# A second home for the down weights, weight loads issued place by place, and three groups of steps moved within one decoder layer

## What was changed

The down weights get a second set of four places: the experts use the two sets in turn. The first experts' 16 loads are no longer issued in one go behind the output projection, but one by one behind the step that frees each place (`gate_ps` counts the gate steps on TensorE, `br_ps` the branch steps, `x1_ps` the output projection). The places of the merge weights are also refilled behind `gate_ps` rather than `br_ps`. Of the 15 selection rounds ahead of the head loop 8 stay, and 7 go into the loop as 14 half rounds. In the loop a memory head's maximum is read straight from its bank, ScalarE takes the exponential from there too, and `norm(i)` comes ahead of `scale(i + 1)`. The level masks are made during the values of the cached sequences, and two of the eight value units are fetched through ScalarE's queue.

```diff
-        gfin = area(M0 + 12368, 1024)
+        gfin = area(M0 + 13136, 1024)
+        down_at = (tuple((KD + j) * 2048 for j in range(DN)), (HT0, Z0 + 3136, Z0 + 5184, OT0))
...
-        EARLY_ROUNDS = 15
+        EARLY_ROUNDS, EXTRA_ROUNDS = 8, 7
+        ACT_UNITS = (18, 21)
...
-                        sp.wait_ge(S("br_ps"), KD * nth + (4 if first else KD))
+                        if old[0] == "g":
+                            sp.wait_ge(S("gate_ps"), KD * nth + (4 if old[-1] == "0" else KD))
+                        else:
+                            sp.wait_ge(S("br_ps"), KD * nth + KD)
...
-            sp.wait_ge(S("x1_ps"), KD)
-            sp.wait_ge(S("pool_stored"), 16 * 7)
...
-                load_gate_up(v0, 0)
-                load_down(v0, 0)
+                sp.wait_ge(S("gate_ps"), 24)
+                up_chunk(v0, 0, 5)
+                down_chunk(v0, 1, 1, 0)
+                sp.wait_ge(*after("xrT_ps", KD))
+                down_chunk(v0, 1, 1, 1)
+                sp.wait_ge(S("pool_stored"), 16 * 7)
+                down_chunk(v0, 0, 0, 1)
+                down_chunk(v0, 0, 0, 2)
+                sp.wait_ge(S("merge_step"), 17)
+                down_chunk(v0, 1, 1, 2)
+                sp.wait_ge(S("br_ps"), 24)
+                for j in (2, 3, 4):
+                    up_chunk(v0, 0, j)
+                sp.wait_ge(S("x1_ps"), 4)
+                for j in (6, 7):
+                    up_chunk(v0, 0, j)
+                sp.wait_ge(S("x1_ps"), KD)
+                expert_biases(v0, 0)
+                for j in (0, 1):
+                    up_chunk(v0, 0, j)
+                down_chunk(v0, 0, 0, 0)
+                down_chunk(v0, 0, 0, 3)
+                down_chunk(v0, 1, 1, 3)
                 sp.wait_ge(*after("passes_known", 1))
                 sp.reg_load(passes, npass[0:1, 0:1])
                 load_gate_up(v0 + 1, 1)
-                with sp.Fori(0, NE - 2) as e:
-                    v = sp.snap(q * NE + e)
-                    e1, e2 = sp.snap(e + 1), sp.snap(e + 2)
-                    load_gate_up(v + 2, e2)
-                    load_down(v + 1, e1)
-                load_down(v0 + (NE - 1), NE - 1)
+                with sp.Fori(0, NE // 2 - 2) as e2:
+                    for u in range(2):
+                        v, e = sp.snap(q * NE + e2 * 2 + (u + 2)), sp.snap(e2 * 2 + (u + 2))
+                        load_gate_up(v, e)
+                        load_down(v, e, u)
+                for u in range(2):
+                    load_gate_up(v0 + (NE - 2 + u), NE - 2 + u)
+                for u in range(2):
+                    load_down(v0 + (NE - 2 + u), NE - 2 + u, u)
...
             for u, (kind, b) in enumerate(units):
+                if u in ACT_UNITS:
+                    continue
...
+            def load_pages(u, some):
+                kind, b = units[u]
+                if some[0] == 0:
+                    wait_unit_used(act, u - 3)
+                for j in some:
+                    page = act.value_load(ptab[0:1, b * NPAGES + j:b * NPAGES + j + 1], min_val=0, max_val=NPOOL - 1)
+                    act.dma_start(kvbuf[u % 3][:, j * 256:(j + 1) * 256],
+                                  cache_v[0, bass.DynSlice(page, 1)].rearrange("o p h d -> (o p) (h d)")).then_inc(S("act_unit_loaded"), 16)
...
+            load_pages(18, range(0, 4))
             sample_values_out(0)
+            load_pages(18, range(4, 8))
...
+                if b in (2, 3):
+                    load_pages(21, range(4 * (b - 2), 4 * (b - 2) + 4))
...
                 if kind == "mem":
-                    signal(ve.tensor_scalar(smx[:, i % 2, :], src, -P ** -0.5, None, ALU.mult), "att_scaled")
+                    if i >= 2:
+                        ve.wait_ge(S("att_exp"), i - 1)
+                    signal(ve.tensor_reduce(nmx[:, i % 2:i % 2 + 1], src, AX, ALU.max, negate=True), "att_nmax")
+                    return
...
             scale(0)
             for i in range(len(heads_it)):
-                if i + 1 < len(heads_it):
-                    scale(i + 1)
...
                 norm(i)
-                if i % 2 == 0:
-                    link(ve.max(top8[0:8, :], sc8[0:8, :]))
-                else:
-                    link(ve.match_replace(sc8[0:8, :], top8[0:8, :], sc8[0:8, :], TAKEN))
+                if i + 1 < len(heads_it):
+                    scale(i + 1)
+                half_round()
                 ptout(i)
...
+                if i % 2 == 1 and i // 2 < EXTRA_ROUNDS:
+                    half_round()
+                    half_round()
...
             for b in range(NS):
                 if b:
                     qk_norm(b - 1)
                 merge(b)
+                if b == 4:
+                    level_masks()
```

More of the change, by code:

```diff
@@ L168, in program @@
         eps = sb("eps", 1)
-        xc_i, ec_i, lv_i, slot_i = (area(Z0 + 8192 + 64 * i, 64).bitcast(I32) for i in range(4))
+        xc_i, ec_i, lv_i, slot_i = (area(Z0 + 2560 + 64 * i, 64).bitcast(I32) for i in range(4))
         ptab = sb("ptab", 64, I32)
@@ L289, in program @@
         Sg = area(M0 + 8768, 3, SLOTS)
-        Sw = area(M0 + 8960, 3, P)
-        SwT = area(M0 + 9344, 3 * P)
-        brow = area(M0 + 9728, FF)
+        Sw = area(Z0 + 7680, 3, P)
+        SwT = area(Z0 + 8064, 3 * P)
+        brow = area(Z0, FF)
         sq = area(M0 + 5184, 2, NT)
         yout = area(M0, 3, 1024)
-        gfin = area(M0 + 12368, 1024)
-        assert M0 + 13392 <= Z0, (M0 + 13392, Z0)
+        gfin = area(M0 + 13136, 1024)
+        assert M0 + 14160 <= Z0 and M0 + 8960 <= HT0
+        assert HT0 + 2048 <= OT0 and OT0 + 2048 <= M0 + 13136 and Z0 + 5184 + 2048 <= PROB0
+        down_at = (tuple((KD + j) * 2048 for j in range(DN)), (HT0, Z0 + 3136, Z0 + 5184, OT0))
         bdn = area(Z0 + 10540, 256)
@@ L361, in wait_unit @@
             per = 16 * NPAGES
-            got = sum(32 if units[m][0][0] == "m" else per for m in range(n % 3, n + 1, 3))
+            if n in ACT_UNITS:
+                eng.wait_ge(S("act_unit_loaded"), per * (ACT_UNITS.index(n) + 1))
+                return
+            got = sum(32 if units[m][0][0] == "m" else per for m in range(n % 3, n + 1, 3) if m not in ACT_UNITS)
             eng.wait_ge(S(f"kv{n % 3}_loaded"), got)
@@ L385, in program @@
                    [("dsa", a, h) for a in range(2) for h in range(8)]
+        NMEM = 8
         def width(it):
@@ L434, in _ @@
                     else:
-                        first = old[0] == "g" and old[-1] == "0"
                         nth = MERGE_ORDER.index(int(old[1] if old[0] == "g" else old[2]))
-                        sp.wait_ge(S("br_ps"), KD * nth + (4 if first else KD))
+                        if old[0] == "g":
+                            sp.wait_ge(S("gate_ps"), KD * nth + (4 if old[-1] == "0" else KD))
+                        else:
+                            sp.wait_ge(S("br_ps"), KD * nth + KD)
                 done = S(f"slot{i % RING_SLOTS}_loaded")
@@ L452, in _, with up_chunk, expert_biases @@
                     sp.dma_start(piece_view(name), src).then_inc(done, 16)
[L455 to L459, removed]
+            def up_chunk(v, e, j):
+                sp.wait_ge(S("gu_free"), v * KD + (j + 1))
+                sp.dma_start(ring[:, j, :], w_gate_up[0, bass.DynSlice(e, 1), j * P:(j + 1) * P, :]
+                             .rearrange("o p n -> (o p) n")).then_inc(S(f"up{j}_loaded"), 16)
+            def expert_biases(v, e):
                 sp.wait_ge(S("bias_ps"), v + 1)
@@ L463, in load_gate_up, with down_chunk, load_down @@
                         .then_inc(S("brow_loaded"), 16)
-            def load_down(v, e):
-                for j in range(DN):
[L467 to L471, removed]
-            sp.wait_ge(S("x1_ps"), KD)
-            sp.wait_ge(S("pool_stored"), 16 * 7)
+            def load_gate_up(v, e):
+                for j in range(KD):
+                    up_chunk(v, e, j)
+                expert_biases(v, e)
+            def down_chunk(free, e, home, j):
+                sp.wait_ge(S("dn_free"), free * DN + (j + 1))
+                r0 = j * 2 * P
+                sp.dma_start(area(down_at[home][j], 2, D),
+                             w_down[0, bass.DynSlice(e, 1), r0:r0 + 2 * P, :]
+                             .rearrange("o (c p) n -> p (o c) n", p=P)).then_inc(S(f"down{home}{j}_loaded"), 16)
+            def load_down(v, e, home):
+                for j in range(DN):
+                    down_chunk(v - 1, e, home, j)
             sp.sem_inc(S("gu_free"), KD)
@@ L560, in _ @@
             select(seq32t[0:32, :], ALU.is_ge, 3, [[4, 8]], -1, 0.0)
-            link(pool.iota(xc_i[:, :], pattern=[[1, 64]], base=0, channel_multiplier=0))
-            link(pool.iota(slot_i[:, :], pattern=[[1, 64]], base=0, channel_multiplier=0))
-            link(pool.iota(ec_i[:, :], pattern=[[0, 64]], base=0, channel_multiplier=1))
             pool.sem_inc(S("consts_ready"), 1)
@@ L582, in _ @@
```

(79 more changed lines are left out.)

## The program it belongs to

```python
(g_qkv, g_z, g_b, g_a, d_q, d_k, d_v, i_q, i_k, i_w, m_q, gates) = in_proj(xp, norm_attn[l], w_in[l])
o_g, conv_new, ssm_new = gdn_branch(...)          # gated delta rule, chunks of 64
o_d = dsa_prompt(...)                             # attends to the best scored keys only
o_m = mem_attend(m_q, mk, mv)                     # softmax over 256 memory rows, 4 heads of 128
xp = merge_out(xp, o_g, o_d, o_m, gates, w_branch[l], w_out[l])
xp = xp + moe(rms_norm(xp, norm_ffn[l]), ...)     # top 4 of 32 experts

def dsa_sample(...):                              # 8 sequences, 1024 cached positions in 8 pages each
    sc = index_scores(qi, ki_all, wi)             # one score per position, L = 1025
    _, idx = lax.top_k(sc, n_sel)                 # n_sel = 256
    ...                                           # attention over the chosen cached keys and values

def expert(args):
    xe, e = args
    gu = xe @ w_gu[e] + b_gu[e]
    gate, up = jnp.split(gu, 2, axis=-1)
    gate = jnp.minimum(gate, SWIGLU_LIMIT)
    up = jnp.clip(up, -SWIGLU_LIMIT, SWIGLU_LIMIT)
    glu = gate * jax.nn.sigmoid(SWIGLU_ALPHA * gate)
    return ((up + 1.0) * glu) @ w_dn[e] + b_dn[e]
```

## Baseline

| what | value |
|---|---|
| time, median of 3 | 1644.64 us (1643.57 to 1645.7) |
| the profiled execution: time | 1644.36 us |
| the profiled execution: span | 1642.7 us |
| TensorE (PE) busy | 1502.3 us, 91% |
| VectorE (DVE) busy | 552.9 us, 34% |
| ScalarE (ACT) busy | 233.5 us, 14% |
| GpSimd (POOL) busy | 137.1 us, 8% |
| moved by DMA | 483.66 MB, mean 294 GB/s |

### Its profile

The page is one execution under the profiler, slowest core; times in us unless marked ns, Lnnn a source line. Parts: engine busy times, 40 slices in busy tenths (PEclk is TensorE's granted clock), DMA queues, the critical chain, the costliest instruction groups (busy, mean ns, idle before and its releaser), DMA issues.

```text
span 1642.7 us, 24248 instructions
## 1 busy us (share of the span) xinstructions
PE 1502.3 (91%) x8890; PEld 728.8 (44%) x8890; DVE 552.9 (34%) x1200; ACT 233.5 (14%) x498; POOL 137.1 (8%) x255
## 2 busy tenths in 40 slices
PE   4996999979897889899999999999999999999997
PEld 3664666557686668233333333332332333233233
DVE  2288766602633333222222222221221222222123
ACT  2112443300110012101010100100100100101002
POOL 5200341341210000000000000000000000000000
PEclk9998999999999779899999999999999999999999
DMA  8533444465102122999999999999999999999994
GB/s 269 205 117 130 155 154 154 142 166 160 52 3 104 45 69 79 419 417 419 416 419 417 416 419 417 418 419 416 419 419 416 419 418 416 419 417 418 418 416 169
DMA packets 111179, 483.66 MB, mean 294 GB/s; under 512 B 16038, under 2 KB 17678, under 8 KB 78345
## 3 DMA queue, kind: packets, MB, share of 16 engines
q1 hardware_dynamic: 97744, 450.58, 68.5%
q0 software_dynamic: 10816, 30.39, 6.1%
q10 hardware_dynamic: 2560, 1.92, 0.4%
HBM read 478.86 MB, written 4.08 MB: 294 GB/s over the span
## 4 chain that ended last, share of the span: by engine, by line
PE 45%; SPq 20%; DMA 18%; DVE 10%; issue 5%; ACT 1%; POOLq 1%; ACTq 0%; POOL 0%; DVEq 0%
PE bank L961 41%; DMA arena<-in_w_gate_up_dram 15%; SPq L469 11%; SPq L458 7%; PE bank L964 3%; SPq L462 2%; DMA arena<-in_w_down_dram 2%; DVE arena L1863 1%; DVE top L1862 1%; POOLq L579 1%; DVE arena L1936 1%; DMA arena<-in_cache_v_dram 1%; DVE arena L1823 0%; DVE arena L1913 0%; POOL arena L580 0%
## 5 line engine op out<-in xcount | busy, mean ns | idle before, releaser
L961 PE MATMUL bank<-arena 128*64 128x512 f32 (+12 forms) x7622 | 1359.7, 456 | 83.8 <-DMA arena<-in_w_gate_up_dram 26.0
L961 PEld LDWEIGHTS bank<-arena 128*64 128x64 f32 (+7 forms) x7622 | 612.7, 153 | 742.0 <-issue 487.3
L2309 DVE TENSOR_TENSOR arena<-arena,bank 128x528 f32<-128x528 f32 x132 | 84.1, 699 | 339.1 <-PE bank L961 339.1
L964 PE MATMUL bank<-ident,arena 128*128 128x128 f32 (+6 forms) x824 | 137.9, 291 | 41.8 <-DVE svT L1774 16.8
L964 PEld LDWEIGHTS bank<-ident,arena 128*128 128x128 f32 (+6 forms) x824 | 93.6, 144 | 145.7 <-issue 94.4
L916 ACT ACTIVATE arena<-bank 128x512 f32<-128x512 f32 x33 | 19.7, 597 | 599.4 <-PE bank L961 599.4
L2295 DVE TENSOR_SCALAR arena<-bank 128x512 f32<-128x512 f32 x32 | 22.1, 692 | 198.8 <-PE bank L961 198.8
L2290 DVE COPY arena<-bank 128x264 f32<-128x264 f32 x32 | 13.9, 433 | 162.7 <-PE bank L964 162.7
L933 ACT ACTIVATE arena<-bank 128x512 f32<-128x512 f32 x32 | 19.1, 597 | 208.6 <-PE bank L961 208.6
L580 POOL DMA_DIRECT2D arena<-in_cache_k_dram x64 | 34.5, 540 | 55.4 <-issue 55.4
L580 POOL DMA_DIRECT2D arena<-in_cache_v_dram x64 | 34.5, 540 | 48.5 <-issue 45.8
(11 more groups left out here) (319 smaller groups left out, 583.2 us busy)
## 6 DMA issues: line engine op xcount, KB each, us to landing
arena<-in_w_gate_up_dram SPq DMA_DIRECT2D x256, 1024.0 KB, 20.6
arena<-in_w_down_dram SPq DMA_DIRECT2D x128, 1024.0 KB, 24.8
arena<-in_w_in_dram SPq DMA_DIRECT2D x12, 2048.0 KB, 8.5
arena<-in_cache_k_dram POOLq DMA_DIRECT2D x64, 128.0 KB, 2.3
arena<-in_cache_v_dram POOLq DMA_DIRECT2D x64, 128.0 KB, 2.3
arena<-in_w_mem_kv_dram SPq DMA_DIRECT2D x2, 2048.0 KB, 9.8
arena<-in_cache_mem_k_dram POOLq DMA_DIRECT2D x8, 512.0 KB, 8.9
arena<-in_w_branch_dram SPq DMA_DIRECT2D x2, 2048.0 KB, 10.0
```

The lines of the kernel that those rows point to most:

```text
L961: return pe.matmul(out, lhsT, rhs, start=start, stop=stop, **kw)
L964: return pe.transpose(out, in_, ident[0:m, 0:m])
L2309: ve.tensor_tensor(at, at, both(SPREAD_AT[c]), ALU.add).then_inc(S("y_added"), 1)
```

## Timing with the edit

Faster: a run takes 0.53% less time than it did.

| | before | after |
|---|---|---|
| time, median of 7 runs each | 1644.64 us | 1636.9 us (1631.28 to 1637.98) |
| ratio | | 0.9947, 95% interval 0.9932 to 0.9961 |
| the profiled execution: time, span | 1644.36, 1642.7 us | 1632.67, 1630.6 us |

The kernel is about 8 us faster, where 38 were forecast.

A forecast was written before the change was run, and what follows sets the result against it. The prediction took the weight stream (30.1 us per expert) to bound the experts, 60% of the span, and TensorE to set the pace ahead of them. 1644.6 - 24 - 14 gave about 1606 us, range 1592 to 1620.

The forecast's parts named there:

- 24 us among the experts: In the experts: gain from early weights, less waits for freed places, plus the removed stream pause at the end; about 24 us.
- 14 ahead of them: Ahead of the experts: two stretches of TensorE idling shortened, moving the experts' start forward by about 14 us.
- each early 1 MB place: At the first expert's start: 16 places full instead of some 6.6, 9.4 more at 2.51 us each, worth 23.6 us.
- The waits for free places at the start: First experts: stream waits about 2 us for the first freed place, 3 us more while TensorE paces the first two.
- The pause of the stream at the end: Last down weights: the old stream paused 4 to 6 us for places; the second home removes most, 5 us.
- TensorE's own pace: In the experts: TensorE needs about 28.4 us for one expert, against 30.1 us for streaming its weights.
- The rival named in the prediction: TensorE binds the experts, losing the 24 us; half rounds cost 17 us, early holes return 9: 1653 us; no chance given.
- The hole at 120 us: Between 120 and 180 us, TensorE idle 13 us: moving seven selection rounds and the masks away returns 9 us.
- the 14 half rounds: In the head loop: they hold a transpose up, costing less than about 1 us.
- The hole at 340 us: Between 340 and 380 us, TensorE idle 9 us for cached values: two units on another queue return 8 us.
- The masks: Between 340 and 380 us: making the masks there costs 2 us.

## Review

### Why the prediction was wrong

The prediction named a faster kernel and was right in that, but gave 1606 us (1592 to 1620) for a measured 1636.9 us against 1644.6. It promised 24 us among the experts and 14 ahead of them; the profiled execution shows 8 and 4, so 16 us are missing among the experts and 10 ahead of them.

**The main cause: weights that arrive early help only if TensorE needs them next.** The prediction said that what counts is how much has landed when the first expert begins, and valued each early 1 MB place at 2.51 us of streaming. This is the step that failed. TensorE's order is gate and up of expert v, then down of v-1. With the second set of places for down weights the stream loads down of v behind gate and up of v, a whole expert earlier than TensorE uses it. Four of the 16 early places, the second expert's down weights (10 us of streaming), thus lie for good in weights that nobody waits for, while each gate-and-up matmul needs four places more of the stream than before. The waits say the same: for gate-and-up weights they rose from 26.0 to 38.2 us between 700 and 1600 us, and for down weights they fell from 13.8 to none. Two runs show it. ScalarE copies the next expert's tokens once for each expert, 33 times in all, and these copies mark the experts' starts. With the second set taken out and only 12 places loaded early, the 19th copy came 513.4 us after the first, against 512.1 in the changed kernel and 517.2 before; of the 1.3 us, 1.2 lie in the first expert, which ran at a lower granted clock. So the four extra places brought nothing forward. With the same 16 early places but the order of loads switched in mid-course to gate and up of v+1 ahead of down of v, four experts ran in 27.97 instead of 30.4 us each and 9.1 us came back, of which 6 were left in the time (1630.87 us).

**The waits for free places at the start were mis-sized.** The prediction allowed 2 + 3 us for the time in which the stream finds no place free. In the 90 us from 660 us on, 32.4 MB streamed instead of 37.7, which is 12.6 us. With all 16 places full the stream can only follow TensorE, which frees one gate-and-up place after the other, and it moved 7 GB/s in the first 5 us; before, with places still empty, it ran through at 415 to 421 GB/s. An estimate from these numbers: at 660 us 16 places have landed against some 4 before (300 GB/s over 15 us, less 0.5 MB of another transfer), so the stream is 31 us ahead; 12.6 are given back and 10 lie in the wrong weights, which leaves 8. The copies in the middle of the experts stand 9.2 us earlier than before, of which 4.0 are the earlier start.

**The pause of the stream at the end** was put at 5 us. It did vanish, but its worth was 3: from the 19th copy to the end it is 459.4 us, against 462.4 before and 462.5 with the second set of places taken out. After the last wait for weights, which ends at 1559.6 us, TensorE itself needs 56 us for what is left, so the last weights no longer set the end.

**TensorE's own pace** was estimated at 28.4 us for an expert and is 27.97. It sets the pace of the first experts, nine of 32 in the kernel after instead of eight before, and of the last one; the stream sets it for the others. The rival named in the prediction, that its pace would bind all experts, did not happen.

**The hole at 120 us**, where TensorE stood idle beside VectorE's selection rounds, was to give 9 us back for the rounds and masks moved away, less 1 in the head loop. The first exponential of the loop did come 7.4 us earlier in the profiled execution (154.0 to 146.6). But 6.1 were lost again in the loop, which takes 126.9 instead of 120.8 us from its first exponential to its last. The prediction feared the 14 half rounds, and looked past the new order of steps: `scale` of the next head now stands between `norm` and `ptout`, the copy of the transposed weights that TensorE waits for, and TensorE's waits for this copy rose from 1.5 to 11.1 us. With the old order and the half rounds left in the loop it took 120.6 us, and the kernel 1629.47 us. With the rounds back ahead of the loop and the new order kept, it took 127.9 us, and the kernel 1640.64 us: moving the rounds is worth about 4 us of the whole time by itself, half of what was promised.

**The hole at 340 us**, where TensorE waits for cached values, was to give 8 us back through the second queue. Next to nothing came: the wait is 8.8 us in one piece, where there were 10.4 in all before (9.1 of them between 340 and 380 us) and the longest was 7.5. The step that failed is the reading of the wait: faster issue was to end it, but TensorE waited for DMA engines that also carried 2 MB of branch weights. ScalarE had issued the last of a unit's eight pages by 347.9 us, and it took 15.4 us to land; in the kernel before, the page behind the wait of 7.5 us had taken 9.2 us among the same weights, against a median of 2.3. With those weights held back until the seventh of the eight value steps, the wait was gone and the kernel took 1624.8 us, about 11 us less. The Trainium skill, page "DMA: Bandwidth & Descriptors", section "Issuing engines are not separate DMA queues", says that transfers started by the scalar, sync or gpsimd engine run on the same 16 DMA engines and interleave; the trace agrees, where a page took 15.4 us to land beside the branch weights. The masks, put at 2 us there, were not tried alone, and neither was the second queue: whether it brings anything once the weights are held is open.

**What stays open:** the median gain is 7.7 us and that of the profiled executions 12.1. The first expert's copy stands at 659.1, 662.7 and 665.4 us in three executions whose code is the same up to the experts' weights (the changed kernel, the one with the order of loads switched and the one without the second set of places), with granted clocks of 0.91, 0.91 and 0.74 between 140 and 160 us and of 0.88, 0.77 and 0.77 between 360 and 390 us. That the rest of the difference is this clock is likely, but it was not tried. For the same reason the 7.4 us at the first exponential are uncertain: in four other kernels with the same code up to there it came at 147.0, 147.9, 150.1 and 150.1 us.

### What to carry to other kernels

When a stream of weights is the bound, count early transfers in the consumer's order: for each wait, how much of the stream lies ahead of the piece that it needs. A deeper buffer for the operand that is used late only pulls its loads forward and pushes the others back, unless the order of issue spends the lead on the one that is waited for. And before adding a queue for a slow gather, look at what else the DMA engines carry in that stretch: holding one bulk load back by about 24 us showed no cost and gained 11 us, more than the whole change.

### What the runs showed of the hardware

- The page loads of 128 KB issued by GpSimd land in 2.3 us at the median over the kernel before; ScalarE's last page, issued among 2 MB of branch weights, took 15.4 us, while all transfers together moved 227 GB/s (345 to 365 us). That is about half the rate of the expert weights (417 GB/s), with the DMA engines 0.93 busy. With the branch weights held back, ScalarE's eight pages landed in 2.7 us at the median instead of 5.5.
- A wait of TensorE can cost more than itself. Behind the 8.8 us the granted clock was 0.88 between 360 and 390 us, which means a part of it at the lower level of 1.2 GHz; with the wait gone it was 0.94 there. Removing the wait of 8.8 us gave 10.7 us back between the head loop and the first expert, in one profiled execution of each kernel; that the clock makes up the rest was not shown.
